# A hybrid decoder layer on eight cores: DRAM tensors stored in tile order, the input statistic from self-products on TensorE, full-height bias matmuls, and ScalarE's gelu and tanh side by side

### What is the reference?

```python
def token_mixer(h, ...):                       # h = rms_norm(x)
    zu, zv, xr, gr = split(h @ w_in)           # 1024 -> 4 x 512
    u = gelu(zu); v = layer_norm(gelu(zv))
    ws = tril(w_s)                             # 4 heads, 128 x 128
    s = einsum('htp,bnphd->bnthd', ws, v) + b_s
    y_g = u * s
    xc = causal_dwconv(xr)                     # 4 taps
    r, i = sigmoid(xc @ w_a + b_a), sigmoid(xc @ w_x + b_x)   # 8 heads of 64
    log_a = -8 * r * softplus(-lam)
    hh = scan(h_t = exp(log_a) * h_(t-1) + sqrt(-expm1(2 * log_a)) * i * xc)
    y_r = gelu(gr) * hh
    return concat(rms_norm(y_g), rms_norm(y_r)) @ w_out

h = x + rms_norm(token_mixer(rms_norm(x)))
h = h + rms_norm(cross_attention(rms_norm(h), rms_norm(mem)))   # 4 heads, 256 memory tokens
out = h + rms_norm((silu(n @ w_gate) * (n @ w_up)) @ w_down)    # n = rms_norm(h), 2816 wide
```

### What does the change do?

Every tensor in DRAM is stored in the order in which a tile of it lies on the partitions, so that each partition's part of a transfer is one contiguous run; x is kept in blocks of 256 positions and its on-chip tile has a half index in front. The sums of squares no longer come from VectorE's squares: TensorE multiplies x blocks of 128 positions by themselves (32 matmuls of 128 columns for a tile), VectorE takes the diagonal with an identity mask, and one float32 matmul with ones spreads it (for the gMLP blocks VectorE's accumulator sums the diagonal instead). Bias matmuls take 128 rows instead of 33, and the gMLP block bias is one matmul of 512 columns per block instead of four of 128. In ScalarE's program the root of the gMLP output norm and gelu(gr) move, so that gelu, square, cast and tanh stand together.

```diff
-    xsT = din("xsT", [D, SEQ])
-    memT = din("memT", [D, 256])
-    w_in_d = din("w_in", [D, 2048])
+    xs_d = din("xs", [SEQ // NF, 128, KC * NF])
+    mem_d = din("memp", [128, KC * 256])
+    w_xr_d = din("w_xr", [2, 128, KC * 256])
+    w_uvg_d = din("w_uvg", [3, 128, KC * 512])
...
+    w_down_d = din("w_down", [2, 128, FH * D])
...
-    h1d = nc.dram_tensor("h1d", [D, SEG], F32).ap()
+    h1d = nc.dram_tensor("h1d", [NMT, 128, KC * NM], F32).ap()
...
-                e.dma_start(out=xb[t % 2], in_=colblk(xsT, t, NT)).then_inc(l_x[t % 2], 16)
+                e.dma_start(out=xb[t % 2].rearrange("p (s k) n -> p s (k n)", s=2),
+                            in_=xs_d[2 * t:2 * t + 2].rearrange("s p c -> p s c")).then_inc(l_x[t % 2], 16)
...
-                e.dma_start(out=colblk(h1d, n, NM), in_=yw[n % 3], accum_op=ALU.add).then_inc(h1s[n % 3], 16)
+                e.dma_start(out=h1d[n], in_=flat(yw[n % 3]), accum_op=ALU.add).then_inc(h1s[n % 3], 16)
...
-                    e.dma_start(out=wd[:, FH:FC, :], in_=rows(w_down_d[FH * 128:DFF, :])).then_inc(f_w[5], 16)
+                    e.dma_start(out=flat(wd[:, FH:FC, :]), in_=w_down_d[1]).then_inc(f_w[5], 16)
...
             def stat(t):
                 e.wait_ge(l_sq, t + 1)
                 single(6, l_ln, t + 1)
-                group(6, NT, [(ones1024, sq[:, k, :]) for k in range(KC)]).then_inc(l_st, 1)
+                e.matmul(ps[6], lhsT=onesf, rhs=dg, start=True, stop=True).then_inc(l_st, 1)
+
+            def gram(t):
...
+                single(6, l_sq, t + 1)
+                for b in range(4):
+                    for k in range(KC):
+                        x = xb[t % 2][:, KC * (b // 2) + k, 128 * (b % 2):128 * (b % 2) + 128]
+                        ins = e.matmul(ps[6][:, 128 * b:128 * b + 128], lhsT=x, rhs=x, start=(k == 0), stop=(k == KC - 1))
+                ins.then_inc(l_gm, 1)
...
-                        e.matmul(p[:, j * NT:(j + 1) * NT], lhsT=biasT[0:33, b0 + c * 128:b0 + (c + 1) * 128],
-                                 rhs=obig[0:33, :], start=True, stop=False)
+                        e.matmul(p[:, j * NT:(j + 1) * NT], lhsT=biasT[:, b0 + c * 128:b0 + (c + 1) * 128],
+                                 rhs=obig, start=True, stop=False)
...
-            def g_stat(j):
-                e.wait_ge(g_sq, j + 1)
-                single(6, g_sl, j + 1)
+            def g_gram(j):
+                e.wait_ge(g_x[j % 2], 16 * (j // 2 + 1))
+                single(7, g_sq, j + 1)
                 for b in range(2):
                     for k in range(KC):
-                        ins = e.matmul(ps[6][:, b:b + 1], lhsT=sqg[:, k, b * 128:(b + 1) * 128], rhs=ones1024[:, 0:1],
-                                       start=(k == 0), stop=(k == KC - 1))
+                        x = xg[j % 2][:, k, b * 128:(b + 1) * 128]
+                        ins = e.matmul(ps[7][:, 128 * b:128 * b + 128], lhsT=x, rhs=x, start=(k == 0), stop=(k == KC - 1))
                 ins.then_inc(g_st, 1)
...
                 for b in range(2):
+                    e.matmul(ps[b], lhsT=browL, rhs=browR, start=True, stop=False)
                     for h in range(4):
                         hs = slice(h * 128, (h + 1) * 128)
-                        e.matmul(pair[0][:, b * 512 + h * 128:b * 512 + (h + 1) * 128], lhsT=wsr[b][:, hs], rhs=vb[b][:, hs],
-                                 start=True, stop=False)
-                        ins = e.matmul(pair[0][:, b * 512 + h * 128:b * 512 + (h + 1) * 128], lhsT=browL[0:33, hs],
-                                       rhs=browR[0:33, hs], start=False, stop=True)
+                        ins = e.matmul(ps[b][:, hs], lhsT=wsr[b][:, hs], rhs=vb[b][:, hs], start=False, stop=(h == 3))
...
                 if t == -1:
+                    gram(1)
                     stat(1)
+                elif t < NS - 2 and t != N_PRE:
+                    gram(t + 2)
...
                 if j2 is not None:
                     g_ysq(2 * j2)
                     g_ysq(2 * j2 + 1)
+                if j3 is not None and t <= N_PRE:
+                    g_tev(j3)
+                if j2 is not None and t == N_PRE:
                     g_yrstd(j2)
                 tanh(t + 1, 0)
                 cast(t + 1, 1)
                 if i is not None:
                     o_evac(2 * i)
                 tanh(t + 1, 1)
+                if N_PRE <= t + 1 < NS - 1:
+                    o_gelu(t + 1 - N_PRE)
+                if j2 is not None and t < N_PRE:
+                    g_yrstd(j2)
...
-                if N_PRE <= t + 1 < NS - 1:
-                    o_gelu(t + 1 - N_PRE)
...
-                TT(flat(sq), flat(xb[t % 2]), flat(xb[t % 2]), ALU.mult).then_inc(l_sq, 1)
+                TT(dg.rearrange("p (b n) -> p b n", b=4), ps[6].rearrange("p (b n) -> p b n", b=4),
+                   ident.unsqueeze(1).to_broadcast([128, 4, 128]), ALU.mult).then_inc(l_sq, 1)
```

More of the change, by code:

```diff
@@ L69, in din @@
         return nc.dram_tensor(name, shape, F32, kind="ExternalInput").ap()
-    xsT = din("xsT", [D, SEQ])
-    memT = din("memT", [D, 256])
-    w_in_d = din("w_in", [D, 2048])
[L73 to L79, removed]
+    xs_d = din("xs", [SEQ // NF, 128, KC * NF])
+    mem_d = din("memp", [128, KC * 256])
+    w_xr_d = din("w_xr", [2, 128, KC * 256])
+    w_uvg_d = din("w_uvg", [3, 128, KC * 512])
+    w_out_d = din("w_out", [128, KC * D])
+    w_q_d = din("w_q", [128, KC * D])
+    w_kv_d = din("w_kv", [2, 128, KC * D])
+    w_o_d = din("w_o", [128, KC * D])
+    w_gate_d = din("w_gate", [2, 128, KC * DFF // 2])
+    w_up_d = din("w_up", [2, 128, KC * DFF // 2])
+    w_down_d = din("w_down", [2, 128, FH * D])
     vecs_d = din("vecs", [128, NV])
     lng_d = din("lng", [128, 1024])
-    lnb_d = din("lnb", [1, 512])
+    lnb_d = din("lnb", [128, 512])
     brow_d = din("brow", [1, 1024])
@@ L180, in build_program @@
         krs = ar.at(aw_end, [256], F32)
-        lng, ggm, sqg = ar.at(y_off, [512], F32), ar.at(y_off + 2048, [512], F32), ar.at(y_off + 4096, [KC, NM], BF16)
+        lng, ggm = ar.at(y_off, [512], F32), ar.at(y_off + 2048, [512], F32)
         ar.off = A_BASE
-        xb = [ar.alloc([KC, NT], BF16) for _ in range(2)]
+        xb = [ar.alloc([2 * KC, NF], BF16) for _ in range(2)]
         thr = [ar.alloc([4, NT], F32) for _ in range(2)]
         sq_off = ar.off
-        sq = ar.alloc([KC, NT], BF16)
+        ar.off += 8192
         osq = ar.at(sq_off, [KC, NM], BF16)
+        dg, gjk = ar.at(sq_off + 4096, [NT], F32), ar.at(sq_off + 6144, [256], F32)
+        onesf = ar.at(sq_off + 7168, [128], F32)
         xr_off = ar.off
@@ L213, in build_program, with chunk, halves @@
         gs, mv, rv = gst[:, 0:4], gst[:, 4:8], gst[:, 8:10]
-        ysum, yr2, gbn = gst[:, 12:14], gst[:, 14:16], gst[:, 16:28]
+        ysum, yr2, gbn, gsq = gst[:, 12:14], gst[:, 14:16], gst[:, 16:28], gst[:, 28:32]
         def V(col):
             return vecs[:, col:col + 1]
[L219 to L223, removed]
+        def chunk(tile, k):
+            return tile.rearrange("p (s k) n -> p s k n", s=2)[:, :, k, :]
+        def halves(ap):
+            return ap.rearrange("p (s n) -> p s n", s=2)
         def flat(ap):
@@ L367, in sync_prog @@
             e.dma_start(out=biasT[32:33, :], in_=blo[0:1, :]).then_inc(c_bld, 16)
-            e.dma_start(out=mt, in_=rows(memT)).then_inc(k_x, 16)
+            e.dma_start(out=flat(mt), in_=mem_d).then_inc(k_x, 16)
             e.wait_ge(l_xc, 4)
-            e.dma_start(out=wus, in_=rows(w_in_d[:, 0:512])).then_inc(c_wus, 16)
+            e.dma_start(out=flat(wus), in_=w_uvg_d[0]).then_inc(c_wus, 16)
             e.dma_start(out=wsf, in_=wsT_d).then_inc(c_wst, 16)
@@ L376, in sync_prog @@
             e.wait_ge(c_fu, KC)
-            e.dma_start(out=wus, in_=rows(w_in_d[:, 512:1024])).then_inc(c_wvs, 16)
+            e.dma_start(out=flat(wus), in_=w_uvg_d[1]).then_inc(c_wvs, 16)
             def h1_copy(k, t):
                 e.wait_ge(l_h, t)
-                e.dma_start(out=h1d[k * 128:(k + 1) * 128, :], in_=xsT[k * 128:(k + 1) * 128, OWN0:SEQ]).then_inc(h1c, 16)
+                e.dma_start(out=h1d[k], in_=xs_d[OWN0 // NF + k]).then_inc(h1c, 16)
             for k in range(5):
@@ L386, in sync_prog @@
             e.wait_ge(l_u, lpos[("K", 3, 0)] + 1)
-            e.dma_start(out=wgs, in_=rows(w_in_d[:, 1536:2048])).then_inc(c_wgs, 16)
+            e.dma_start(out=flat(wgs), in_=w_uvg_d[2]).then_inc(c_wgs, 16)
             for k in range(5, KC):
@@ L456, in pool_prog @@
                     e.wait_ge(l_u, lpos[("UV", 15, 0)] + 1)
-                    e.dma_start(out=w_out, in_=rows(w_out_d)).then_inc(c_wout, 16)
+                    e.dma_start(out=flat(w_out), in_=w_out_d).then_inc(c_wout, 16)
                 x_tile(t)
@@ L460, in pool_prog @@
                     e.wait_ge(l_xc, 4)
-                    e.dma_start(out=wkv, in_=rows(w_kv_d[:, 0:1024])).then_inc(c_wk, 16)
+                    e.dma_start(out=flat(wkv), in_=w_kv_d[0]).then_inc(c_wk, 16)
```

(86 more changed lines are left out.)

106 lines of the change are left out of this document (62 added, 44 removed).

### Where does the old version spend its time?

One profiled execution on the slowest core, in us unless ns is written; L12 is line 12 of the kernel. 1 busy time (PEld: TensorE's weight loads), 2 busy tenths in 40 slices (PEclk: granted clock), 3 DMA queues, 4 the chain that ended last, 5 costly groups with the idle time before them and its releaser, 6 DMA issues.

```text
span 1362.1 us, 22593 instructions; the slowest of 8 cores (1347.5 to 1362.1 us)
## 1 busy us (share of the span) xinstructions
PE 1203.5 (88%) x8657; PEld 835.0 (61%) x8657; DVE 752.0 (55%) x999; ACT 735.7 (54%) x1051; POOL 71.7 (5%) x82
## 2 busy tenths in 40 slices
PE   2778789999999978977979998889999999999996
PEld 0223334344443433535768887768888888888885
DVE  2689598888999778586455555312131313313131
ACT  2767467777878657578547667414233333423332
POOL 1001000000000000001101110100000000000000
PEclk9789899899999989978989999989999999999998
DMA  8485939423653144057976979890110101011000
GB/s 225 136 110 113 128 61 143 74 32 55 152 91 49 17 77 64 15 92 139 146 146 105 162 127 169 122 157 15 49 64 1 63 1 63 16 48 63 1 32 32
DMA packets 87947, 114.30 MB, mean 84 GB/s; under 512 B 2337, under 2 KB 68257, under 8 KB 86818
## 3 DMA queue, kind: packets, MB, share of 16 engines
q0 software_dynamic: 51296, 62.66, 33.6%
q1 hardware_dynamic: 36546, 50.20, 11.9%
HBM read 133.56 MB, written 33.55 MB: 123 GB/s over the span
## 4 chain that ended last, share of the span: by engine, by line
PE 57%; ACT 14%; DVE 9%; DMA 9%; issue 8%; SPq 1%; ACTq 0%; DVEq 0%; POOLq 0%
ACT mem L957 12%; PE pmem L931 11%; PE pmem L913 10%; PE pmem L916 10%; PE pmem L551 7%; DMA mem<-xsT 6%; PE pmem L545 4%; PE pmem L664 3%; DMA mem<-w_down 3%; DVE mem L1361 3%; DVE mem L1353 3%; PE pmem L825 2%; PE pmem L574 2%; PE pmem L572 2%; ACT L957 2%
## 5 line engine op out<-in xcount | busy, mean ns | idle before, releaser
L957 ACT ACTIVATE mem<-pmem 128x512 f32<-128x512 f32 (+7 forms) x322 | 250.6, 800 | 433.3 <-PE pmem L916 194.2
L1361 DVE SCALAR_TENSOR_TENSOR mem<-mem 128x512 f32<-128x512 f32 (+4 forms) x472 | 315.8, 736 | 149.3 <-ACT mem L957 142.8
L957 ACT ACTIVATE mem<-mem 128x512 f32<-128x512 f32 (+7 forms) x342 | 291.4, 892 | 50.6 <-DVE mem L1361 18.6
L1353 DVE TENSOR_TENSOR mem<-mem 128x1024 f32<-128x1024 f32 (+5 forms) x94 | 151.3, 1624 | 110.2 <-ACT mem L957 87.8
L1353 DVE TENSOR_TENSOR mem<-mem,pmem 128x512 bf16<-128x512 f32 (+1 forms) x96 | 69.6, 731 | 252.0 <-ACT mem L957 242.3
L913 PE MATMUL pmem<-mem 128*128 128x256 bf16 x1408 | 182.5, 273 | 0.0
L916 PE MATMUL pmem<-mem 128*128 128x256 bf16 x1408 | 182.5, 273 | 0.0
L551 PE MATMUL pmem<-mem 128*128 128x512 bf16 x640 | 160.6, 409 | 14.6 <-DVE mem L1353 14.4
L931 PE MATMUL pmem<-mem 128*128 128x256 bf16 x1408 | 158.9, 275 | 6.7 <-DMA mem<-w_down 6.7
L931 PEld LDWEIGHTS pmem<-mem 128*128 128x128 bf16 x1408 | 138.9, 99 | 24.3 <-issue 7.0
L957 ACT ACT_TABLE_LOAD x83 | 106.5, 1283 | 83.2 <-PE pmem L574 42.9
(11 more groups left out here) (81 smaller groups left out, 870.0 us busy)
## 6 DMA issues: line engine op xcount, KB each, us to landing
h1d<-mem POOLq DMA_DIRECT2D x16, 1024.0 KB, 10.3
mem<-h1d SPq DMA_DIRECT2D x16, 1024.0 KB, 5.9
mem<-xsT POOLq DMA_DIRECT2D x13, 1024.0 KB, 14.4
h1d<-xsT SPq DMA_DIRECT2D x8, 1024.0 KB, 10.3
outT<-mem SPq DMA_DIRECT2D x16, 512.0 KB, 2.8
mem<-xsT SPq DMA_DIRECT2D x6, 1024.0 KB, 16.0
mem<-w_in SPq DMA_DIRECT2D x3, 2048.0 KB, 14.7
mem<-w_gate POOLq DMA_DIRECT2D x8, 704.0 KB, 16.0
```

What stands on the lines that cost most here:

```text
L957: return e.activation(out=out, in_=in_, func=func, **kw)
L1353: return e.tensor_tensor(out=out, in0=a, in1=b, op=op)
L1361: return e.scalar_tensor_tensor(out=out, in0=a, scalar=s, in1=b, op0=op0, op1=op1)
```

### How fast was the old version?

| | us |
|---|---|
| two timed runs | 1361.94 and 1478.66, median 1420.3 |
| the profiled execution's own time | 1363.65 |
| its span (slowest core, core 1) | 1362.1 |
| spans of the eight cores | 1347.5 to 1362.1 |
| busy on that core: TensorE, VectorE, ScalarE | 1203.5, 752.0, 735.7 |
| the 83 table loads of ScalarE | 106.5 |
| stage by time: recurrence and gMLP, attention, feed-forward | to about 670, to 866, to the end |

### What did the forecast say?

It took 123 us of load waits as on the path, and iterations as bound by nearly full engines, the path passing between them. 1363 - 30 (transfers) - 10 (iterations) gave about 1323 us, 8 times in 10 between 1285 and 1360.

### What happened to the run time?

Slower: a run takes 0.86% more time than it did.

The changed kernel took 1374.2 us (median of nine runs) against 1363.3 us for the kernel before beside it: the ratio is 1.0086, with a 95% interval of 1.0074 to 1.0098. It is slower by a little under one per cent, where 3% faster had been forecast.

What follows compares the result with a forecast made beforehand.

Steps and rivals of the forecast that it cites:

- The sum inside an iteration: Inside the iterations, all engines' gains and losses together: 10 us net gain counted.
- VectorE's part: A tile's square of 2.29 us becomes a diagonal of 0.7 us; with the gMLP's square about 2.3 us less an iteration.
- TensorE's added work: Statistic matmuls in the iterations: 1.5 us more a tile, 1 us more a gMLP block, giving back most of VectorE's gain.
- the strongest way to the other side: Long runs save nothing, 2.5 us more TensorE in each of 16 iterations: about 1393 us; slower by over 2% 0.07.
- Transfers: Load waits of 15, 36 and 26 us for x and 46 us for w_down: a quarter off by longer runs, 30 us.
- ScalarE's table loads: Up to two loads of 1.28 us fewer in eight iterations, one in three: about 20 us, half on the path.

### Why was the prediction wrong?

**The main cause.** The statistic by self-products makes VectorE wait for TensorE at two places of each iteration, and VectorE takes its instructions in program order. Before, the square of a tile needed nothing but x (its 20.4 us of idle time in the trace before were all for the load of x). The diagonal needs self-products that TensorE issues late in its own order: those of the gMLP block last in the iteration, those of the tile behind the second half of the projection. Behind each diagonal stood work on which the next iteration hangs: the evacuation of the projection, and the clamp, with the gain, the root and the gates after it. VectorE stood idle for 79.6 us between 50 and 540 us ahead of the diagonals. With the two diagonals moved a few instructions later in VectorE's program, and no instruction changed on any engine, the kernel took 1318.6 us instead of 1374.2. Up to the last scan TensorE was then idle 35.4 us less and, for the same matmuls, busy 19.5 us less, at a mean granted clock of 0.96 instead of 0.92. With VectorE's squares put back instead the kernel took 1323.9 us. The Trainium skill, page "PSUM — Partial Sum Buffer", section "Engine vs sequencer instructions", says that the queues of ScalarE, VectorE and GpSimd are strict FIFO. The trace agrees: an evacuation whose input had long been there started 9.8 us after the scan before it, right behind a diagonal that had waited 8.41 us.

**Step by step.**

- *The sum inside an iteration, 10 us net gain: this step failed.* The prediction added and took away busy times, with half of the table loads on the path, and treated VectorE's part as the plain gain of a square of 2.29 us against a diagonal of 0.7. The durations were about right: the diagonal took 0.69 us. What was left out is that the new operation has another input. A square that waited for no engine in the trace became an operation that waits for TensorE, at the head of VectorE's queue. Measured by putting the squares back, the self-products cost 50 us.
- *TensorE's added work, 2.5 us an iteration, as the strongest way to the other side: the right part of the change, the wrong mechanism.* In the trace 32 self-products took 1.80 us and the float32 matmul 0.9 us, against 1.73 us for the eight matmuls before, so a tile costs 1.0 us more and not 1.5; the gMLP block's 16 took 0.9 us against 0.4. (The forecast's 40 us for this case put a gMLP block into each of 16 iterations; only eight have one, which by its own terms makes 32 us.) With all of that work kept and only the diagonals moved, the kernel is 3% faster than the one before.
- *The bias matmuls, put at nothing: a missing term, on the good side.* The forecast had TensorE do more work in every iteration. In all it was busy less: on core 3, 1191.4 us against 1203.8 before, at a mean granted clock no higher (0.953 against 0.956). What the forecast left out are the bias matmuls. A gate's bias and weight matmuls, which alternate, started 0.32 us apart when the bias had 33 rows, and 0.215 us apart with 128 (the rows stand below); with 16 of them a tile that is 1.7 us a tile. The spatial product of a gMLP block with its bias went from 2.6 to about 0.9 us. For 16 tiles and 8 blocks that is, by estimate from these starts, about 40 us of TensorE; no kernel was run with this change alone.
- *Transfers, 30 us from four waits, a quarter off each: about right for the first wait, wrong for the other three, and the sum too large.* The new DRAM layout alone took 1351.9 us, a ratio of 0.9902 to the kernel before: 14 us. The wait for x before the first tile fell from 15.1 to about 12 us, and the waits for x of 36.3 and 25.8 us in the recurrence disappeared altogether, since x was now there in time. But they were not every core's: three of the eight cores had neither of them in their chains, and their spans were 1347.5 to 1355.9 us against 1362.1, so that the 62 us in the chain of the slowest core were worth far less than 62. Core 1, which had both, and core 4, which had neither, were 6.2 us apart before (1362.1 and 1355.9), and with the layout alone they are level (1346.1 and 1346.4). The wait for w_down, 46.25 us, was 45.96 us after. There, longer runs than 4 KB gave the casting queue nothing measurable.
- *ScalarE's table loads, 20 us with half on the path: worth nothing in the changed kernel, and not measured without the waits.* 83 loads became 67 and 106.5 us became 86.0. With ScalarE's order put back, and the self-products kept, the kernel took 1370.8 us, 3 us less than with the new order: the shorter ScalarE only waited longer. With VectorE's squares kept, the new order and the full-height bias matmuls together brought 1351.9 down to 1323.9 us, 28 us. How these 28 us divide between the two was not measured; TensorE's busy time on core 3 fell by 41.7 us between those two kernels (1198.4 to 1156.7 us), about the 40 us estimated above, which speaks for the bias matmuls as the larger part. The Trainium skill, page "ScalarE: Activation LUTs", section "What ACT_TABLE_LOAD costs", puts a switch at about 1283 ns for the load and 1380 ns for a drain. The trace has the first number and not the second: the load starts 0.02 us after the instruction before it ends, and the next starts with its end.

The starts of neighbouring gate matmuls, first in the kernel before (L572 is the bias), then in the changed one (L590 is the bias), both on core 4 and at a granted clock of 1.00:

```profile
322.09 0.39 PE L572 MATMUL pmem<-mem 33*128 33x512 bf16 x1
322.41 0.39 PE L574 MATMUL pmem<-mem 128*128 128x512 bf16 x1
322.74 0.39 PE L572 MATMUL pmem<-mem 33*128 33x512 bf16 x1
```

```profile
324.98 0.38 PE L592 MATMUL pmem<-mem 128*128 128x512 bf16 x1
325.19 0.38 PE L590 MATMUL pmem<-mem 128*128 128x512 bf16 x1
325.41 0.38 PE L592 MATMUL pmem<-mem 128*128 128x512 bf16 x1
```

A table load in ScalarE's timeline of the changed kernel (core 4):

```profile
319.19 0.63 ACT L986 ACTIVATE mem<-mem 128x512 f32<-128x512 f32 x1
319.84 1.28 ACT L986 ACT_TABLE_LOAD   x1
321.14 2.42 ACT L986 ACTIVATE mem<-pmem,mem 128x512 f32<-128x512 f32 x4
```

The forecast of 1323 us would have been right for the kernel with the squares (1323.9), although not for its reasons: layout 14 us, order and bias matmuls 28 us. What it lacked was the 50 us that the self-products took back.

Open is the division of those 28 us. With ScalarE's old order, the self-products and the bias matmuls together cost 19 us (1351.9 to 1370.8), and with the new order the self-products alone cost 50. The two agree if the bias matmuls gain most of the 28 us, as the 19 is then what remains after their gain: 19 and 28 make 47. That is an estimate, and no run has the bias matmuls alone.

### What carries over to other kernels?

When an operation moves from one engine to another, or gets an input from another engine, look first at what it now waits for, where that stands in the other engine's program, and what stands behind it in its own engine's program. An engine with less to do can make the kernel slower if one of its instructions waits at the head of its queue; the column of idle time and its releaser shows it at once, and moving that instruction behind the work that doesn't need it can be worth more than all the busy time saved, here 56 us of 1374. A wait in the chain of the slowest core of many is worth no more than the distance to the cores that don't have it, unless the change makes those faster as well; look at the chain of every core before counting it. And go through the diff for parts that the sum has no term for: the bias matmuls here were one.

### What did the runs show of the hardware?

- A float32 matmul of 512 columns held TensorE for 0.9 us (two instructions, 314.16 to 315.07 us), and a bfloat16 one of the same size 0.22 us at the same granted clock; 32 bfloat16 matmuls of 128 columns, each with its own weights, took 1.80 us, so 56 ns each, although a weight load of that shape is listed at about 100 ns.
- Packets fell from 87947 to 18686 for the same 114 MB. A casting load of an x tile landed after 9.9 us (median) instead of 14.4, the addition into h1d after 8.9 instead of 10.3, but that of w_down (2816 KB) still after about 41 us.
- A matmul of 512 columns and 33 rows in turn with one of 128 rows started 0.32 us after it, and with 128 rows in both 0.215 us, both at a granted clock of 1.00. With 128 columns, 33 and 128 rows in turn started 0.16 us apart.
- With the same instructions, the mean granted clock over the span was 0.953 to 0.957 on the eight cores of the changed kernel and 0.970 to 0.972 with both diagonals later; the kernel before had 0.953 to 0.959 in its median run on the chip of the latter, and 0.954 to 0.959 in its own profile, so that the chip alone is not what raised it.
